# Weight slabs of a hybrid decoder layer: the first ones of each phase are issued ahead of the barrier that opens it

## The chip, the cores and the metric

The kernel runs on the 8 cores of one Trainium2 chip. Its time is the time on the device, in microseconds (us), of the slowest core.

## The reference

One layer of a decoder for 4 prompts of 2048 tokens (plus 16 meta tokens in front) and 128 running sequences of 4 new tokens. D_MODEL is 2048, the MLP is 8192 wide, all arrays are float32.

```python
h = rmsnorm(x, g_mix)
gate, x_lru, z, xbc, dt = split(h @ w_in)           # 2048, 2048, 2048, 3072, 32 columns
xl = causal_conv(x_lru)                             # width 4
r, i = sigmoid(xl @ lru_wa + b), sigmoid(xl @ lru_wx + b)      # per head of 128
a = exp(-8 * r * softplus(-lam)); hl = scan(a, sqrt(1 - a*a) * i * xl)
lru_out = rmsnorm(hl * gelu(gate), g_lru_out)
xs, B, C = silu(causal_conv(xbc))                   # 32 heads of 64, 4 groups, state of 128
y, ssd_state = ssd_chunked(xs, softplus(dt + bias), A, B, C)   # chunks of 128
ssd_out = group_rmsnorm((y + d_skip * xs) * silu(z), g_ssd_out)
x = x + concat(lru_out, ssd_out) @ w_out
x = x + square(relu(rmsnorm(x, g_mlp) @ w_up)) @ w_down
y = rmsnorm(x, g_final)
```

The outputs are y for the prompts and the sequences, and the recurrent, conv and SSM states of both.

## The kernel before

Each core owns one half of one prompt (1024 tokens) and 16 running sequences (64 tokens). The core of a second half needs the states at the end of the first half, so every core first runs the recurrent and the state-space part over the first half of its prompt (tensor `xp`, 1040 tokens) and keeps the states by a flag. Then it works on its own 1092 tokens (`xm`).

The work is a row of phases, all in one SBUF tensor called `arena` in the profile, whose space above a fixed part is laid out anew for each phase. Therefore a barrier stands between phases:

1. `norm_T` of `xp` (tokens to normed, transposed bf16), then the recurrent part of the first pass, eight slabs of 256 columns of `w_in`;
2. barrier 1, then the state-space part of the first pass: `ssd_dt` (32 columns and a chain of small steps on them), then per group two slabs for x and one for B;
3. barrier 2, then `norm_T` of `xm`, loads of the sequences' states, and the recurrent part with its gate, sixteen slabs;
4. barrier 3, then conv states by way of transposes, `ssd_dt`, and per group B, C, x and z slabs between the chunks;
5. barrier 4, then the sample phase: the 16 sequences' SSM states (1 MB each) are loaded, updated and stored, with no weight slab;
6. barrier 5, then the mixed activations `u` (four loads of 2.2 MB from `u_dram`) are normed and projected by `w_out`, in two token halves by four column blocks by four slabs; each tile gets its residual `xm` added and goes to `x1_dram`;
7. barrier 6, then the MLP, in two token halves: 32 slabs of `w_up` (2048 x 256) and 32 of `w_down` (1024 x 512) each.

All weight slabs go through one helper, `load_w`. It has three buffers (`NSLAB` is 3) of 128 x 4096 bf16 in the fixed part of the arena, so they lie outside what the phases lay out anew. It takes them in turn and issues one DMA on POOL's queue, which converts float32 to bf16 on the way. A load waits until the matmuls that read the same buffer three loads earlier are done, and everything behind it in POOL's queue waits too.

The order of all instructions is that of the Python program; `Sched` sorts them by engine and works out the semaphore waits from the keys that each operation reads and writes. `S.barrier()` adds, for each of the five engines, a wait for the last instruction of every other engine and for every DMA issued since the last barrier:

```python
                for i in dmas_since:
                    deps[i] = True
```

`lru_setup`, called behind barrier 2, issues two more loads on POOL's queue (`lru_wa`, `lru_wx`, 512 KB each in bf16), ahead of the phase's first slabs. In the program order POOL has nothing else to do but slab loads, except for a few masks at the start of the kernel and of the sample phase. The loads of `xp`, `xm`, `u_dram`, states and residual tiles, and all stores, are issued on SP's queue.

Of the kernel before, what the change touches and what calls it, by code (L numbers as in the profile page):

```python
# [217 lines left out]
def build(stage=99):  # L218
# [21 lines left out]
    w_out = din("w_out", [4096, D])  # L240
# [15 lines left out]
    with ExitStack() as st:  # L256
# [132 lines left out]
        wslab = [A.alloc([128, 4096], BF16) for _ in range(NSLAB)]  # L389
        wsi = [0]  # L390

        def load_w(src_ap_3d, kc, ncol):
            i = wsi[0] % NSLAB
            wsi[0] += 1
            v = wslab[i][:, 0:kc * ncol].rearrange("p (k n) -> p k n", k=kc)
            key = ("wslab", i)
            dma("pool", v, src_ap_3d, (), [key])
            return v, key

        def w_in_cols(c0, ncol):  # L400
            return w_in[:, c0:c0 + ncol].rearrange("(k p) n -> p k n", p=128)
# [270 lines left out]

        def ssd_dt(xkeys, tiles, chunks, main):
            dtT, dA, acum, decs, dg, decbc, tok = (Z[k] for k in ("dtT", "dA", "acum", "decs", "dg", "decbc", "tok"))
            ds_, dk = load_w(w_in_cols(O4, 32), 16, 32)
            for (c0, n) in tiles:
                bk, pk = nps()
                for kc in range(16):
# [128 lines left out]
                tt(hg, stp, bk[:, 0:512], ADD, [("stmp", s), pk], [("hT", g)])  # L807

        if stage >= 2:
            S.barrier()  # L810
            A.off = PH
            ssd_setup(False)
            ssd_dt(pre_keys, PT, PCH, False)
            for g in range(4 if stage >= 2.2 else 0):
                for sq in range(2):
                    sl, sk = load_w(w_in_cols(O3 + g * 512 + sq * 256, 256), 16, 256)
                    for j in range(2):
                        cc = sq * 2 + j
                        ssd_chan(sl, sk, j * 128, g * 4 + cc, Z["xs"][g % 2][:, cc, :], ("xs", g % 2, cc), PT, pre_keys, False)
                sl, sk = load_w(w_in_cols(O3 + 2048 + g * 128, 128), 16, 128)  # L820
                ssd_chan(sl, sk, 0, 16 + g, Z["Bs"][g % 2], ("Bs", g % 2), PT, pre_keys, False)
                for ci, (c0, q) in enumerate(PCH if stage >= 2.3 else []):
                    xw, kxw, Bt, kBt, _, _ = tok_major(g, ci, c0, q, False)
                    if stage < 2.4:
                        continue
                    state_update(g, ci, q, xw, kxw, Bt, kBt, ci == 0)
                    if ci == 0:
                        cp(hTm[:, g * 512:(g + 1) * 512], hT[:, g * 512:(g + 1) * 512], [("hT", g)], [("hTm", g)])
                if stage < 2.5:
                    continue  # L830
                hg, hm = hT[:, g * 512:(g + 1) * 512], hTm[:, g * 512:(g + 1) * 512]
                tt(hg, hg, hm, SUB, [("hT", g), ("hTm", g)], [("hT", g)])
                stt(hg, hg, cols[:, C_FLAG:C_FLAG + 1], hm, MUL, ADD, [("hT", g), ("hTm", g), "cols"], [("hT", g)])

        S.barrier()
        A.off = PH
        main_keys = norm_T(xm, NM, C_GMIX, xnT, "xnTm")
# [37 lines left out]

        pend = None
        for hq in range(8 if (stage < 2 or stage >= 3) else 0):
            gs_, gk = load_w(w_in_cols(hq * 256, 256), 16, 256)
            xs_, xk = load_w(w_in_cols(O1 + hq * 256, 256), 16, 256)
            tail_proj(xs_, xk, 256, hq * 256, main_keys)  # L880
            for hh in range(2):
                h = hq * 2 + hh
                ub = h % 2
                ur = L["uraw"][ub]
                bk, pk = nps()
                for kc in range(16):
                    mm(bk[:, 0:4], xs_[:, kc, hh * 128:(hh + 1) * 128], xnT[:, kc, 0:4], kc == 0, kc == 15, [xk, main_keys[0]], [pk])
                cp(ur[:, 3:7], bk[:, 0:4], [pk], [("uraw", ub, -1)], eng="act")
                sts = []
                for ti, (c0, n) in enumerate(MT + [ST]):  # L890
                    sample = ti == 2
                    bk, pk = nps()
                    for kc in range(16):
                        mm(bk[:, 0:n], xs_[:, kc, hh * 128:(hh + 1) * 128], xnT[:, kc, c0:c0 + n], kc == 0, kc == 15,
                           [xk] + tile_keys(main_keys, c0, n), [pk])
                    bg, pg = nps()
                    for kc in range(16):
                        mm(bg[:, 0:n], gs_[:, kc, hh * 128:(hh + 1) * 128], xnT[:, kc, c0:c0 + n], kc == 0, kc == 15,
                           [gk] + tile_keys(main_keys, c0, n), [pg])
                    if not sample:  # L900
                        cp(ur[:, 3 + c0:3 + c0 + n], bk[:, 0:n], [pk], [("uraw", ub, ti)])
                        st_ = lru_A(h, n, lambda k, ur=ur, c0=c0, n=n: ur[:, c0 + k:c0 + k + n], [("uraw", ub, ti), ("uraw", ub, ti - 1)])
                    else:
                        ue = uext[ub]
                        cp(ue[:, :, 0:3], lcT[:, h, :].rearrange("p (s k) -> p s k", k=3), ["lcT"], [("uext", ub)])
                        cp(ue[:, :, 3:7], bk[:, 0:64].rearrange("p (s t) -> p s t", t=4), [pk], [("uext", ub)], eng="act")
                        st_ = lru_A(h, 64, lambda k, ue=ue: ue[:, :, k:k + 4], [("uext", ub)], sample=True)
                    gsb = st_["T"]["gs"]
                    cp(gsb[:, 0:n], bg[:, 0:n], [pg], [st_["K"]("gs")], eng="act")
                    sts.append(st_)  # L910
                run_stages(sts)
                if pend is not None:
                    main_B(*pend)
                pend = (h, sts)
# [7 lines left out]
        dma("sp", o_slh, slh, ["tmp_h"], ["out_slh"])  # L922

        if stage >= 3:
            S.barrier()
            A.off = PH
            ssd_setup(True)
# [8 lines left out]
            def proj_units(g):  # L936
# [22 lines left out]
                        ssd_chan(sl, sk, j * 128, g * 4 + cc, xs[:, cc, :], ("xs", gb, cc), MT, main_keys, True)  # L959

                def uB():
                    sl, sk = load_w(w_in_cols(O3 + 2048 + g * 128, 128), 16, 128)
                    tail_proj(sl, sk, 128, 2048 + 2048 + g * 128, main_keys)
                    ssd_chan(sl, sk, 0, 16 + g, Bs, ("Bs", gb), MT, main_keys, True)

# [205 lines left out]

        HALVES = [[(0, 128), (128, 128), (256, 128), (384, 128)], [(512, 128), (640, 128), (768, 128), (896, 128), (1024, 64)]]
        PH_OUT = PH - NM * 16
        if stage >= 6:
            S.barrier()
            A.off = PH_OUT
            ubuf = A.alloc([128, 32, NU], BF16)
# [37 lines left out]
            for hf in range(2):  # L1215
                tiles = HALVES[hf]
                for fb in range(4):
# [3 lines left out]
                        EARLY["hkeys"] = mlp_norm(0)  # L1221
                    bks = [nps() for _ in tiles]
                    for kq in range(4):
                        sl, sk = load_w(w_out[kq * 1024:(kq + 1) * 1024, fb * 512:(fb + 1) * 512].rearrange("(k p) n -> p k n", p=128), 8, 512)
                        for kk in range(8):
                            kc = kq * 8 + kk
                            for ti, (t0, nt) in enumerate(tiles):
# [6 lines left out]
                        dma("sp", x1_dram[t0:t0 + nt, fb * 512:(fb + 1) * 512], x1t[i][0:nt], [("x1t", i)], [("x1d", hf, ti)])  # L1234

        if stage >= 7:
            S.barrier()
            A.off = PH_OUT
            hbuf = A.alloc([128, 64, 576], BF16)
# [6 lines left out]
            for hf in range(2):  # L1246
# [7 lines left out]
                    hkeys = mlp_norm(1)  # L1254
                Ntiles = [(0, 512)] + ([(512, 64)] if hf == 1 else [])
                for jq in range(32):
                    sl, sk = load_w(w_up[:, jq * 256:(jq + 1) * 256].rearrange("(k p) n -> p k n", p=128), 16, 256)
                    for jj in range(2):
                        j = 2 * jq + jj
                        for (c0, n) in Ntiles:  # L1260
# [115 lines left out]
```

How the kernel before makes its waits and increments, by code:

```python
        def run(eng, lst):  # L173
            for op in lst:
                for sem, val in op.waits:
                    eng.wait_ge(sem, val)
                if op.fn is not None:
                    inst = op.fn(eng)
                    if op.sig:
                        inst.then_inc(op.sem, 16 if op.dma else 1)
```

## Time and profile before

| | |
|---|---|
| median of 2 timed runs | 4386.54 us (4348.4 to 4424.67) |
| the profiled execution | 4243.44 us |
| its span, slowest core (core 4) | 4241.9 us |
| spans of the cores | 4180.2 to 4241.9 us |
| busy, of core 4's span | PE 66%, PE weight loads 31%, DVE 34%, ACT 22%, POOL 6% |
| DMA on POOL's queue (weights) | 226.77 MB, 43.3% of the 16 engines' time |
| DMA on SP's queue | 126.85 MB, 11.1% |

PE is TensorE, DVE VectorE, ACT ScalarE, POOL GpSimd and SP SyncE. Busy time is an average over phases with quite different limits, so the places around the barriers have to be read in the trace itself. Times in the rows are us from the start of the span. A row of the timeline says when a run of like instructions starts, how long it is, engine, line, operation, output<-input, shapes and number; in brackets is the idle time of the engine ahead of it and what ended it.

### The profile page before, as it was taken

What the parts mean: (1) busy time and instruction counts of PE and PEld (TensorE: products, weight loads), DVE (VectorE), ACT (ScalarE), POOL (GpSimd) and SP (SyncE); (2) the same over time, 40 slices, a digit from 0 to 9 for tenths busy, and PEclk for the clock granted to TensorE, in tenths of its full rate; (3) what the DMA queues carried; (4) which work ended last, traced back from release to release, by engine and by line L of the source; (5) the groups of instructions that cost most, each with busy time, mean ns of one, the idle gap of its engine ahead of it and who ended that gap; (6) DMA issues with size and microseconds to landing.
All of it is one profiled execution on the core that took longest, in us unless ns stands there. A gap on an engine that the chain in (4) does not pass through costs nothing.

```text
span 4241.9 us, 46530 instructions; the slowest of 8 cores (4180.2 to 4241.9 us)
## 1 busy us (share of the span) xinstructions
PE 2780.5 (66%) x16179; PEld 1331.7 (31%) x16448; DVE 1432.8 (34%) x2715; ACT 942.3 (22%) x1890; POOL 240.4 (6%) x247
## 2 busy tenths in 40 slices
PE   3555578286664497668235257754776994889996
PEld 2222234143332244334135122221232442444332
DVE  3444343444555335555555650010111003111001
ACT  2444323234444133333222000000111002110001
POOL 0000000000000000000000000000011110111000
PEclk9877779588887699789555578977888996999998
DMA  6210322622320344433137639845999996999664
GB/s 122 30 20 1 44 33 26 129 37 40 49 33 19 40 67 62 75 60 60 44 91 208 168 55 167 153 76 83 91 106 109 142 155 127 111 115 122 100 99 94
DMA packets 496365, 356.60 MB, mean 84 GB/s; under 512 B 69404, under 2 KB 470500, under 8 KB 491620
## 3 DMA queue, kind: packets, MB, share of 16 engines
q0 software_dynamic: 368160, 226.77, 43.3%
q1 hardware_dynamic: 127976, 126.85, 11.1%
q8 instruction: 135, 2.21, 0.2%
q14 instruction: 94, 0.77, 0.1%
HBM read 534.13 MB, written 46.22 MB: 137 GB/s over the span
## 4 chain that ended last, share of the span: by engine, by line
PE 40%; DMA 21%; DVE 20%; issue 9%; ACT 9%; DVEq 1%; SPq 1%; ACTq 0%; POOL 0%; POOLq 0%; another core or an unknown queue 0%
PE ps L329 39%; DVE arena L298 9%; DMA arena<-w_up 8%; ACT arena L317 6%; DVE arena L307 6%; DMA arena<-xm 5%; DMA s_ssd<-arena 2%; DMA arena<-ac_dram 2%; ACT L317 2%; DVE arena L302 2%; PE ps L332 1%; DVE arena L323 1%; DMA arena<-u_dram 1%; DVE arena L1194 1%; DVEq L176 1%
## 5 line engine op out<-in xcount | busy, mean ns | idle before, releaser
L329 PE MATMUL ps<-arena 128*128 128x512 bf16 (+6 forms) x15349 | 2656.0, 329 | 1059.7 <-DVE arena L298 347.0
L329 PEld LDWEIGHTS ps<-arena 128*128 128x128 bf16 (+2 forms) x15618 | 1222.8, 104 | 2491.5 <-issue 1567.4
L298 DVE TENSOR_TENSOR arena<-arena 128x512 f32<-128x512 f32 (+10 forms) x827 | 477.3, 581 | 1034.0 <-ACT arena L317 899.4
L317 ACT ACTIVATE arena<-arena 128x512 f32<-128x512 f32 (+11 forms) x473 | 311.8, 685 | 1368.9 <-DVE arena L326 977.7
L298 DVE TENSOR_TENSOR arena<-ps,arena 128x512 bf16<-128x512 f32 (+7 forms) x234 | 180.0, 792 | 929.1 <-PE ps L329 656.5
L307 DVE SCALAR_TENSOR_TENSOR arena<-arena 128x512 bf16<-128x512 f32 (+7 forms) x499 | 309.2, 627 | 403.5 <-ACT arena L317 360.2
L317 ACT ACTIVATE arena<-ps,arena 128x512 f32<-128x512 f32 (+3 forms) x573 | 283.5, 559 | 401.6 <-PE ps L329 397.3
L332 PE MATMUL ps<-arena 128*128 128x128 bf16 (+8 forms) x830 | 131.3, 334 | 367.6 <-DVE arena L302 247.3
L317 ACT ACTIVATE arena<-ps 128x512 f32<-128x512 f32 (+2 forms) x240 | 106.2, 471 | 743.1 <-PE ps L329 561.4
L332 PEld LDWEIGHTS ps<-arena 128*128 128x128 bf16 (+8 forms) x830 | 113.7, 174 | 384.3 <-issue 380.6
L321 ACT CAST arena<-ps 128x512 bf16<-128x512 f32 (+7 forms) x408 | 146.1, 390 | 394.4 <-PE ps L329 277.5
L335 POOL DMA_DIRECT2D arena<-w_in x62 | 70.9, 1148 | 1783.0 <-PE ps L329 1472.2
L302 DVE TENSOR_SCALAR arena<-arena 128x128 bf16<-128x128 bf16 (+5 forms) x376 | 126.1, 338 | 62.0 <-ACT arena L317 33.7
L298 DVE TENSOR_TENSOR arena<-arena,ps 128x512 f32<-128x512 f32 x160 | 110.2, 688 | 78.5 <-PE ps L329 58.0
L317 ACT ACT_TABLE_LOAD x71 | 91.1, 1283 | 137.3 <-PE ps L329 84.3
L335 POOL DMA_DIRECT2D arena<-w_up x64 | 73.1, 1142 | 673.6 <-PE ps L329 577.7
L565 DVE TENSOR_TENSOR_SCAN arena<-arena 128x512 f32<-128x512 f32 (+1 forms) x80 | 85.2, 1065 | 8.3
L335 POOL DMA_DIRECT2D arena<-w_down x64 | 55.9, 874 | 506.2 <-PE ps L329 506.2
L335 POOL DMA_DIRECT2D arena<-w_out x32 | 28.0, 876 | 662.2 <-PE ps L329 473.8
L321 ACT CAST arena<-arena 128x512 bf16<-128x512 f32 x32 | 19.8, 618 | 198.4 <-DVE arena L323 100.7
L323 DVE CAST arena<-ps 128x512 bf16<-128x512 f32 (+1 forms) x80 | 43.4, 585 | 28.7 <-PE ps L329 27.7
L323 DVE COPY arena<-ps 128x16 f32<-128x16 f32 (+7 forms) x116 | 29.2, 263 | 44.9 <-PE ps L332 34.9
(32 smaller groups left out, 152.6 us busy)
## 6 DMA issues: line engine op xcount, KB each, us to landing
arena<-w_up POOLq DMA_DIRECT2D x64, 1024.0 KB, 19.3
arena<-w_down POOLq DMA_DIRECT2D x64, 1024.0 KB, 9.5
arena<-w_in POOLq DMA_DIRECT2D x48, 1024.0 KB, 10.7
arena<-w_out POOLq DMA_DIRECT2D x32, 1024.0 KB, 15.3
arena<-ac_dram SPq DMA_DIRECT2D x32, 512.0 KB, 5.9
s_ssd<-arena SPq DMA_DIRECT2D x16, 1024.0 KB, 6.1
arena<-u_dram SPq DMA_DIRECT2D x4, 2176.0 KB
arena<-xp SPq DMA_DIRECT2D x8, 1024.0 KB, 10.0
```

Of the source, the lines that this page charges most:

```text
L176: eng.wait_ge(sem, val)
L298: S.add(eng, lambda e: e.tensor_tensor(out=out, in0=a, in1=b, op=op), r, w)
L302: S.add(eng, lambda e: e.tensor_scalar(out=out, in0=a, scalar1=s1, scalar2=None, op0=op0), r, w)
L307: S.add(eng, lambda e: e.scalar_tensor_tensor(out=out, in0=a, scalar=s, in1=b, op0=op0, op1=op1), r, w)
L317: S.add("act", lambda e: e.activation(out=out, in_=in_, func=func, **kw), r, w)
L321: S.add("act", lambda e: e.copy(out=out, in_=in_), r, w)
L323: S.add(eng, lambda e: e.tensor_copy(out=out, in_=in_), r, w)
L329: S.add("pe", lambda e: e.matmul(out, lhsT=lhsT, rhs=rhs, start=start, stop=stop), r, w)
L332: S.add("pe", lambda e: e.transpose(out=out, in_=in_, identity=ident), r, w)
L335: S.add(q, lambda e: e.dma_start(out=out, in_=in_), r, w, dma=True)
L565: S.dve(lambda e: e.tensor_tensor_scan(out=hs[:, 0:n], data0=ra[:, 0:n], data1=m[:, 0:n], initial=init, op0=MUL, op1=ADD), [K("ra"), K("m" ...
L1194: S.dve(lambda e: e.reciprocal(out=rstd, in_=rstd), ["rstd"], ["rstd"])
```

## The change

A dictionary `PREF` and a function `prefetch_w` are added. `prefetch_w` calls `load_w` and keeps the buffer under a tag; a later `load_w` with that tag returns it and issues nothing. Calls of `prefetch_w` stand ahead of five of the six barriers: one slab ahead of barrier 1, two ahead of barriers 2, 3, 5 and 6. Slab loads come in the same order and take the same buffers as before, and every byte is loaded once, as before. The two loads of `lru_setup` now come behind the phase's first two slabs.

```diff
+        PREF = {}
+        def prefetch_w(src_ap_3d, kc, ncol, tag):
+            PREF[tag] = load_w(src_ap_3d, kc, ncol)
-        def load_w(src_ap_3d, kc, ncol):
+        def load_w(src_ap_3d, kc, ncol, tag=None):
+            if tag is not None and tag in PREF:
+                return PREF.pop(tag)
             i = wsi[0] % NSLAB
...
-            ds_, dk = load_w(w_in_cols(O4, 32), 16, 32)
+            ds_, dk = load_w(w_in_cols(O4, 32), 16, 32, tag="dt")
...
         if stage >= 2:
+            prefetch_w(w_in_cols(O4, 32), 16, 32, "dt")
             S.barrier()
...
+        prefetch_w(w_in_cols(0, 256), 16, 256, ("g", 0))
+        prefetch_w(w_in_cols(O1, 256), 16, 256, ("x", 0))
         S.barrier()
...
         if stage >= 3:
+            prefetch_w(w_in_cols(O4, 32), 16, 32, "dt")
+            prefetch_w(w_in_cols(O3 + 2048, 128), 16, 128, ("B", 0))
             S.barrier()
...
         if stage >= 6:
+            prefetch_w(w_out_src(0, 0), 8, 512, ("wo", 0, 0, 0))
+            prefetch_w(w_out_src(1, 0), 8, 512, ("wo", 0, 0, 1))
             S.barrier()
...
         if stage >= 7:
+            prefetch_w(w_up_src(0), 16, 256, ("wu", 0, 0))
+            prefetch_w(w_up_src(1), 16, 256, ("wu", 0, 1))
             S.barrier()
```

The remaining lines of the diff only pass the tags at the calls of `load_w` (gate and x slabs, B slabs, `w_out`, `w_up`) and name the sources `w_out_src` and `w_up_src`.

## Rows read from the trace of the kernel before

**Rows 1.** List of cores: span and mean granted TensorE clock

```profile
core 4: 4241.9 us, clock 0.815
```

**Rows 2.** The page's 40 slices, busy tenths, PE and DMA engines

```profile
PE   3555578286664497668235257754776994889996
...
DMA  6210322622320344433137639845999996999664
```

**Rows 3.** Timeline around barrier 1

```profile
440.91 0.09 DVE L326 MEMSET arena<- 128x3 bf16 x2 [0.66 <-issue]
442.23 3.42 POOL L335 DMA_DIRECT2D arena<-w_in  x3 [167.31 <-issue]
...
448.66 9.60 PE L329 MATMUL ps<-arena 128*32 128x16 bf16 x48 [29.35 <-DMA arena<-w_in]
```

**Rows 4.** Timeline behind barrier 2

```profile
770.85 3.44 POOL L335 DMA_DIRECT2D arena<-w_in  x3
...
792.68 0.06 DVE L326 MEMSET arena<- 128x2 f32 x1
796.39 1.91 ACT L317 ACTIVATE arena<-arena 128x2048 bf16<-128x2048 f32 x1 [9.14 <-DMA arena<-xm]
...
857.50 4.03 PE L329 MATMUL ps<-arena 128*67 128x256 bf16 x32
```

**Rows 5.** The chain that ended last, around barrier 3: start, us, what

```profile
1401.09 11.76 DMA s_lru_h<-arena
...
1413.27 4.11 DMA arena<-st_ssd_conv
...
1419.62 6.53 DMA arena<-st_ssd_conv
```

**Rows 6.** Timeline behind barrier 4 and behind barrier 5

```profile
2178.43 0.66 POOL L1057 TENSOR_SCALAR_AFFINE_SELECT arena<-arena 64x16 f32<-64x16 f32 x1
...
2382.02 1.36 DVE L298 TENSOR_TENSOR arena<-arena 128x1088 bf16<-128x1088 bf16 x2 [19.06 <-DMA arena<-u_dram]
...
2396.08 1.36 DVE L298 TENSOR_TENSOR arena<-arena 128x1088 bf16<-128x1088 bf16 x2 [6.33 <-DMA arena<-u_dram]
```

**Rows 7.** DMA queues from 2366 to 2430: packets, MB, share of 16 engines

```profile
q1 hardware_dynamic: 4304, 9.18, 48.5%
q0 software_dynamic: 3120, 3.15, 32.0%
```

**Rows 8.** Windows: length, busy us PE PEld DVE ACT POOL, PEclk, DMA share, GB/s

```profile
2180.00:2190.00 10.00, 6.88 (x44) 6.24 (x43) 3.40 (x6) 3.63 (x17) 0.00 (x0) 0.50 0.10 14
2190.00:2200.00 10.00, 2.29 (x28) 1.74 (x28) 6.95 (x13) 2.56 (x9) 0.00 (x0) 0.50 0.70 194
...
2366.00:2382.00 16.00, 0.00 (x0) 0.00 (x0) 0.00 (x0) 0.00 (x0) 2.67 (x3) 0.50 0.87 201
2382.00:2396.00 14.00, 6.75 (x23) 2.23 (x24) 5.71 (x8) 0.00 (x0) 0.00 (x0) 0.62 1.08 243
```

**Rows 9.** Timeline around barrier 6

```profile
2868.45 0.87 POOL L335 DMA_DIRECT2D arena<-w_out  x1 [17.45 <-PE ps L329]
...
2925.73 0.68 DVE L298 TENSOR_TENSOR arena<-ps,arena 64x512 f32<-64x512 f32 x1 [6.46 <-DMA arena<-xm]
...
2932.45 3.42 POOL L335 DMA_DIRECT2D arena<-w_up  x3 [63.13 <-issue]
2953.74 9.54 PE L329 MATMUL ps<-arena 128*128 128x512 bf16 x31 [54.76 <-DMA arena<-w_up]
```

**Rows 10.** Windows around barrier 6 and in the two w_up stretches

```profile
2870.00:2899.00 29.00, 28.66 (x109) 9.16 (x111) 1.37 (x2) 0.00 (x0) 0.00 (x0) 1.00 0.35 64
2899.00:2932.00 33.00, 0.00 (x0) 0.00 (x0) 2.76 (x5) 0.00 (x0) 0.00 (x0) 0.58 0.37 64
...
3000.00:3290.00 290.00, 213.46 (x871) 90.72 (x890) 38.08 (x55) 32.84 (x55) 30.28 (x27) 0.87 1.00 103
...
3584.00:3874.00 290.00, 256.68 (x2014) 132.44 (x2045) 58.66 (x128) 45.27 (x127) 34.85 (x31) 0.97 1.05 113
```

More of the change, by code:

```diff
@@ L819, in build @@
                         ssd_chan(sl, sk, j * 128, g * 4 + cc, Z["xs"][g % 2][:, cc, :], ("xs", g % 2, cc), PT, pre_keys, False)
-                sl, sk = load_w(w_in_cols(O3 + 2048 + g * 128, 128), 16, 128)
+                sl, sk = load_w(w_in_cols(O3 + 2048 + g * 128, 128), 16, 128, tag=("B", g))
                 ssd_chan(sl, sk, 0, 16 + g, Z["Bs"][g % 2], ("Bs", g % 2), PT, pre_keys, False)
@@ L877, in build @@
         for hq in range(8 if (stage < 2 or stage >= 3) else 0):
-            gs_, gk = load_w(w_in_cols(hq * 256, 256), 16, 256)
-            xs_, xk = load_w(w_in_cols(O1 + hq * 256, 256), 16, 256)
+            gs_, gk = load_w(w_in_cols(hq * 256, 256), 16, 256, tag=("g", hq))
+            xs_, xk = load_w(w_in_cols(O1 + hq * 256, 256), 16, 256, tag=("x", hq))
             tail_proj(xs_, xk, 256, hq * 256, main_keys)
@@ L961, in uB @@
                 def uB():
-                    sl, sk = load_w(w_in_cols(O3 + 2048 + g * 128, 128), 16, 128)
+                    sl, sk = load_w(w_in_cols(O3 + 2048 + g * 128, 128), 16, 128, tag=("B", g))
                     tail_proj(sl, sk, 128, 2048 + 2048 + g * 128, main_keys)
@@ L1173, in build, with w_out_src, w_up_src @@
         PH_OUT = PH - NM * 16
+        def w_out_src(kq, fb):
+            return w_out[kq * 1024:(kq + 1) * 1024, fb * 512:(fb + 1) * 512].rearrange("(k p) n -> p k n", p=128)
+        def w_up_src(jq):
+            return w_up[:, jq * 256:(jq + 1) * 256].rearrange("(k p) n -> p k n", p=128)
         if stage >= 6:
+            prefetch_w(w_out_src(0, 0), 8, 512, ("wo", 0, 0, 0))
+            prefetch_w(w_out_src(1, 0), 8, 512, ("wo", 0, 0, 1))
             S.barrier()
@@ L1223, in build @@
                     for kq in range(4):
-                        sl, sk = load_w(w_out[kq * 1024:(kq + 1) * 1024, fb * 512:(fb + 1) * 512].rearrange("(k p) n -> p k n", p=128), 8, 512)
+                        sl, sk = load_w(w_out_src(kq, fb), 8, 512, tag=("wo", hf, fb, kq))
                         for kk in range(8):
@@ L1256, in build @@
                 for jq in range(32):
-                    sl, sk = load_w(w_up[:, jq * 256:(jq + 1) * 256].rearrange("(k p) n -> p k n", p=128), 16, 256)
+                    sl, sk = load_w(w_up_src(jq), 16, 256, tag=("wu", hf, jq))
                     for jj in range(2):
```

## The prediction

> **What bounds the kernel now.** I read the list of cores first: core 4 sets the span, 4241.9 us [rows 1], and everything below is its trace. The profiled execution took 4243.44 us, so 1.5 us lie around the span. The page's slices come next [rows 2]. PE is never the bound for the whole: it is half busy through the two recurrent and the two state-space phases, where the chain runs over DVE, ACT and short PE pieces, and near 9 tenths only in the last quarter. DMA is idle in much of the first half and at 9 tenths from slice 30 on, which is where the MLP's weights stream. So a weight load is a bound in two kinds of place: at a phase start, where everybody stands behind the barrier and the first slab is issued only then, and in the stretches in which the DMA engines have no idle time. The change touches both. I therefore went to the timeline around each of the five barriers ahead of which something is now issued, and asked what ended the last wait there. The sixth in the kernel, which I count as the fourth, stands ahead of the sample phase and has no slab behind it.
>
> **Barrier 1, recurrent to state-space, first pass.** DVE is through the barrier at 440.91 (a memset), POOL issues the 32-column slab at 442.23, and PE's first matmul starts at 448.66, its wait ended by that DMA [rows 3]. In the changed kernel the slab is the ninth load. POOL has by then stood idle for 167.31 us since its eighth load, and the buffer that the ninth takes comes free one slab's work after the eighth's did, so it has landed long before the barrier, and PE can start with DVE, near 441.1: 448.66 - 441.1 = 7.5 us. The DVE, ACT and PE chain of the 32 columns hangs on that matmul, so all of it moves. Bounds: 6.2 (POOL's issue to PE's start) to 7.5. I take 7.5. The one DMA instruction moved costs POOL some 1 us in a stretch in which it has nothing else to do.
>
> **Barrier 2, into the main recurrent phase.** Here the slabs are not what PE waits for: PE only begins to use them at 857.50, after the norm of nine token tiles, without a wait [rows 4]. Their cover is that norm, and it stays. What they do cost is DMA time beside the xm tiles: ACT starts its third tile at 796.39 after 9.14 us of idle that a load of xm ended, while DVE was done with the second tile at 792.68 [rows 4]. Two of the three slabs issued from 770.85 (and queued behind the two recurrent weight tables) go elsewhere; the third and the tables stay. If the tile is then in time, the gain is 796.39 - 792.9 = 3.5 us; if what stays is enough to delay it, nothing. I take 3, since two of the three slabs are most of the bytes. POOL's order changes too: the slabs now go ahead of the tables; nobody waits for the tables until after the norm.
>
> **Barrier 3, into the main state-space phase.** The barrier ends with a store of the recurrent state, 11.76 us, and then two loads of the conv state in series stand on the chain, 4.11 and 6.53 us [rows 5]. The slab of 32 columns is needed only behind them. The second load was 2.4 us slower than the first while slabs were in flight; two of three are now gone. Gain 0 to 2.4; I take 1.5.
>
> **Barrier 5, into the output projection.** The slabs that are moved (two of 1 MB in bf16) are needed by PE over 100 us later, so PE gains nothing from them directly. But they run beside the four loads of u, on which DVE waits: first at 2382.02, then 6.33 us for the second, at 2396.08 [rows 6]. In 64 us from the barrier on, the three slabs held the 16 DMA engines for 32.0% and u for 48.5% [rows 7]: 6.8 us of engine time a slab, and, with 0.87 to 1.08 busy [rows 8], no idle time to hide them in. If both removed slabs had run ahead of the second u load, it would land 13.7 us earlier; DVE however has 7.7 us of work on the first u load (2382.02 to 2389.75), so at most 2396.08 - 2389.75 = 6.3 us come out, plus what the first load gains. If the remaining slab still takes its turns beside the first u load, as one slab did before, the first gains nothing and the second one slab less something: 4 us. I take 4, with 0 to 11.
>
> They have to go somewhere, and this is the one barrier where that has a price. POOL reaches the two issues right behind its last mask at 2179.1 [rows 6], in the sample phase. DMA is at 0.10 for the next 10 us and then at 0.70 as the SSM states come in [rows 8]. Of 13.7 us of slab work some 9 fit into the hole; up to 4.7 us push the first states back, and the rest of that phase is paced by states. I take 2 us of cost, bounds 0 to 4.7. Net for barrier 5: +2, between -5 and +11.
>
> That is what a page of the Trainium skill warns of: DMA: Bandwidth & Descriptors (Issuing engines are not separate DMA queues) says that transfers from whatever issuer share the same 16 engines, so moving a transfer frees nothing unless the new place is idle. The same page of the Trainium skill (Queues, rings and completion order) has each engine alternate between queues by packet; by that rule the u queue gets only every second turn until the last slab is through, which gives the 4 us above rather than 11. The trace agrees in that u and the slabs both progress in the stretch; no row shows the turns.
>
> **Barrier 6, into the MLP.** The clearest one. The last add of the output projection starts at 2925.73, POOL issues three slabs of w_up at 2932.45, and PE starts at 2953.74, its wait ended by the first [rows 9]. PE has been idle since 2899 [rows 10], because the last five residual tiles are loaded, added and stored one behind the other. In the changed kernel the first two slabs take the buffers of the second and third slab of the last output block. The fourth was issued at 2868.45, when the first was used up [rows 9]; PE works at 28.66/109 = 0.263 us a matmul [rows 10], 40 to a slab, so the next two buffers fall free near 2879 and 2889.5, while DMA is at 0.35 to 0.37 [rows 10]. Both slabs have landed by about 2911 even at the 21.3 us that the first one took behind the barrier; the barrier opens at 2931.5. So its wait for them (a barrier here waits for every DMA issued before it, the new ones too) costs nothing, with 20 us to spare. What is late next is the third slab, still issued behind the barrier: at the same 21.3 us it lands at 2953, when PE has done the two it holds (2931.5 + 9.5 + 32 x 213.46/871 = 2949 [rows 9, 10]), a new wait of 4 us. Still it is two slabs further on at that moment.
>
> Whether that survives depends on what bounds the stretch: from 3000 to 3290 DMA is at 1.00, PE is busy 213 of 290 us, and 27 slabs are issued, 10.7 us each [rows 10]. The stretch ends with its last slab, so two slabs fewer to load behind the barrier are 2 x 10.7 = 21.5 us, and w_down behind it, where PE is full, just moves. The prefetch shares DMA with the residual loads, which are on the chain into the barrier: 0 to 3 us. I take 20.5, bounds 16 to 25.
>
> **Sum.** 7.5 + 3 + 1.5 + 2 + 20.5 = 34.5 us. The ends added up: 6 + 0 + 0 - 5 + 16 = 17 and 7.5 + 3.5 + 2.4 + 11 + 25 = 49. On the profiled execution that is 4243.4 - 34.5 = 4209, 0.8% less. The two timed runs are 4348.4 and 4424.67, median 4386.54, 3.4% above the profiled one. I take the same microseconds off the median, since the terms are waits and not shares: 4386.5 - 34.5 = 4352. The spread between those two runs is 1.7%, so about 2% is the least that a measurement of this kernel tells from no change, and the forecast is well inside it.
>
> **Rivals.** (a) Only the waits at the heads of phases go, not the DMA-bound ones: if w_up's rate is set by the turn of three buffers and not by the engines, PE starts early but catches up with the loads again, and the two slabs are given back by the end of the stretch. Then barrier 6 gives nearly nothing and the sum is 14 us: 4372. Against it is DMA at 1.00 with PE at 0.87 clock and 74% busy [rows 10]. (b) Slower: the rate of the w_up stream falls. It is not fixed: 10.7 us a slab in the first half, 290/31 = 9.35 in the second, both with DMA full [rows 10], and all eight cores draw on the memory at once. If starting two slabs ahead leaves the cores' streams lying worse on each other, and the second half runs at 10.7 as well, 32 x 1.35 = 43 us are lost against 34.5 gained: +9 us, 4395. It decides from 1.1 us a slab on. Nothing in the trace ties the rate to the start, though. (c) The change does not do what it says: slabs are prefetched but wait in POOL's queue behind something, or the barrier waits for them. Only at barrier 6 is it close, and there 20 us are left; it would cost that term and leave 14 us, as in (a).
>
> **Chances.** Forecast 0.68, (a) with (c) 0.17, (b) 0.15. All three lie within 2%. The times themselves scatter more than the cases differ: two runs lie 38 us either side of their median and the profiled one 143 below. From the ends 4338 and 4370 of the sum, (a) and (b), and that scatter, I take 4275 to 4415. Faster by over 2% (4299) needs the scatter to add some 50 us to the gain: 0.12. Slower by over 2% (4474) needs (b) and scatter together: 0.04. Within: 0.84.
>
> **What would show it.** In the changed profile: PE's first 32-column matmul within 1 us of DVE's memset behind barrier 1; the third xm tile not waited for; no wait on w_up ahead of PE's first MLP matmul, and instead one of some 4 us ahead of its third slab; the second u load some 4 us sooner behind its barrier; the first state of the sample phase up to 5 us later; the stretch from barrier 6 to w_down shorter by about 20 us. The forecast is wrong if the last is not there, or if the barrier into the MLP opens later by more than 3 us.

## The result and the profile after

The changed kernel takes 4229.84 us (median of 34 runs, 4205.19 to 4436.97), the kernel before, over more runs than the two shown ahead of the prediction, 4252.48 us (33 runs, 4224.39 to 4424.67). The ratio is 0.995, 95% interval 0.9934 to 0.9966: about 21 us, or 14 to 28, less. In part of the executions of either kernel a half of the chip shows a lower granted clock (0.74 to 0.80 in place of 0.82) and the time is some 100 us longer; the ratio leaves these out, and the two timed runs that I set out from (4348.4 and 4424.67, median 4386.54), whose cores are not on record, belong with them by their times (29 such executions of the kernel before, all above 4289 us) and above all others (42, up to 4267 us). The forecast was 34.5 us less, and 4352 us. The gain has the sign of the forecast and three fifths of its size; the forecast time is 122 us too high, since it set out from these two runs.

The profiled execution after took 4227.06 us; its slowest core is core 3 (core 4 before, [rows 1]). List of cores, span and mean granted clock:

```profile
core 3: 4225.5 us, clock 0.816
core 4: 4204.5 us, clock 0.817
...
core 7: 4172.4 us, clock 0.821
```

The page's slices, PE and DMA, look as before [rows 2] but for single digits, none of which can be put down to the change.

```profile
PE   3555678276654498568235257856778975889996
...
DMA  6210423431320243433147539838999995998664
```

So the places have to be read one by one. All rows that follow are of core 3. Timeline around barrier 1, which answers to [rows 3]:

```profile
438.40 0.09 DVE L326 MEMSET arena<- 128x3 bf16 x2 [0.73 <-issue]
439.07 9.84 PE L329 MATMUL ps<-arena 128*32 128x16 bf16 x48 [22.35 <-DVE arena L326]
439.66 2.28 POOL L335 DMA_DIRECT2D arena<-w_in  x2 [124.23 <-PE ps L329]
```

PE starts 0.67 us after DVE's memset, where it was 7.75 us, and two slabs are issued behind the barrier in place of three. Timeline behind barrier 2, which answers to [rows 4]:

```profile
759.88 1.14 POOL L335 DMA_DIRECT2D arena<-lru_wa  x1 [35.05 <-DVE arena L326]
...
762.14 1.16 POOL L335 DMA_DIRECT2D arena<-w_in  x1
...
782.25 0.06 DVE L326 MEMSET arena<- 128x2 f32 x1
785.59 1.91 ACT L317 ACTIVATE arena<-arena 128x2048 bf16<-128x2048 f32 x1 [8.76 <-DMA arena<-xm]
```

One slab behind the two tables instead of three, and the third token tile is as late as ever: ACT still waits 8.76 us for it (9.14 before). The chain around barrier 3, to [rows 5]:

```profile
1389.07 13.29 DMA s_lru_h<-arena
1402.87 7.64 DMA arena<-st_ssd_conv
...
1412.74 3.79 DMA arena<-st_ssd_conv
```

The second conv load has become fast (3.79 in place of 6.53 us) but the first slow (7.64, was 4.11), and the store in front of the barrier, which the forecast did not look at, took 13.29 in place of 11.76 us; why is taken up below. Timeline behind barriers 4 and 5, to [rows 6]:

```profile
2171.19 1.80 POOL L335 DMA_DIRECT2D arena<-w_out  x2
...
2184.15 1.15 PE L329 MATMUL ps<-arena 64*64 64x64 bf16 x14 [3.37 <-DVE arena L298]
2188.30 1.47 DVE L298 TENSOR_TENSOR arena<-arena 64x512 f32<-64x512 f32 x2 [3.20 <-DMA arena<-ac_dram]
2191.86 1.15 PE L329 MATMUL ps<-arena 64*64 64x64 bf16 x14 [6.56 <-DVE arena L298]
...
2376.15 1.36 DVE L298 TENSOR_TENSOR arena<-arena 128x1088 bf16<-128x1088 bf16 x2 [15.45 <-DMA arena<-u_dram]
...
2388.46 1.36 DVE L298 TENSOR_TENSOR arena<-arena 128x1088 bf16<-128x1088 bf16 x2 [4.56 <-DMA arena<-u_dram]
```

The same third group in the trace of the kernel before, core 4:

```profile
2196.43 1.14 PE L329 MATMUL ps<-arena 64*64 64x64 bf16 x14 [3.27 <-DVE arena L298]
```

The slabs go out right behind the masks of the sample phase. The price is 3.2 us on the mean of the cores (table below), most of it not at the states: PE's third group of small matmuls waits 6.56 us in place of 3.27, for a decay row (`Rb_s`, read from `ac_dram`) whose small load now stands beside the slabs. From the barrier to the first work on a state it is 27.6 us on every core in the five profiles without these slabs and 29.7 to 30.4 (means of the cores) in the nine with them: 2.4 of the 3.2 us. In the projection the two loads of u leave DVE idle for 15.45 and 4.56 us, before for 19.06 and 6.33. For the first load that compares two different cores and not two kernels: over all cores of all profiles DVE starts on it 12.8 to 13.1 us behind the barrier without the slabs and 12.5 to 12.9 with them. On the second it starts at 26.2 to 27.3 us without and at 22.4 to 24.0 with, 3.2 us sooner. Timeline around barrier 6, to [rows 9]:

```profile
2865.58 1.14 POOL L335 DMA_DIRECT2D arena<-w_up  x1 [9.37 <-PE ps L329]
2876.15 1.14 POOL L335 DMA_DIRECT2D arena<-w_up  x1 [9.43 <-PE ps L329]
...
2911.84 1.14 POOL L335 DMA_DIRECT2D arena<-w_up  x1 [34.55 <-issue]
2912.11 22.55 PE L329 MATMUL ps<-arena 128*128 128x512 bf16 x96 [26.23 <-issue]
2941.75 8.62 PE L329 MATMUL ps<-arena 128*128 128x512 bf16 x29 [7.09 <-DMA arena<-w_up]
```

The two slabs are issued as their buffers fall free, 46 and 36 us ahead of the barrier, and PE starts with the barrier, works off three slabs in a row and stands for 7.09 us at the fourth (on the eight cores the first such wait comes between the third and the sixth slab).

**The places over all profiles.** One core of one execution scatters by more than these effects. So I took the same events from every profiled execution of this study on all eight cores, and the mean of the cores. The columns are us: from the start to PE's first 32-column matmul (1), from there to the first table load behind barrier 2 (1-2), from one barrier to the next by the first DMA issued or memset behind it (2-3 to 5-6), from barrier 6 to the 32nd w_up issue, those ahead of the barrier counted (6-32), and from there to the end.

```
                slabs ahead of      1    1-2    2-3    3-4    4-5    5-6   6-32    end
before          none            445.9  320.0  639.5  764.4  193.8  547.8  295.6  1001.3
before_again    none            445.9  319.8  636.6  764.2  194.7  544.0  300.3   997.6
only_mlp        6               445.3  319.6  637.1  764.0  193.7  541.7  270.9  1007.5
no_mlp          1 2 3 5         440.4  321.1  641.1  763.5  197.2  539.4  300.7  1008.1
after           1 2 3 5 6       440.9  320.9  643.8  764.9  197.8  540.6  294.0  1003.9
after_again     1 2 3 5 6       440.4  321.2  642.1  764.6  196.0  542.1  281.1   996.4
no_wout         1 2 3 6         440.0  321.1  643.1  765.0  194.9  546.4  277.2   993.6
no_dt           2 3 5 6         446.1  320.0  641.4  763.5  197.9  544.2  283.6   995.7
no_b3           1 2 5 6         440.3  321.1  641.9  763.2  197.8  537.0  283.2   997.0
half_matmuls    1 2 3 5 6       439.8  320.7  643.2  767.2  196.8  540.9  287.4  1030.6
half_bytes      1 2 3 5 6       440.9  321.0  644.7  763.5  196.7  543.1  204.9   997.1
dt_and_mlp3     1, three at 6   440.3  321.2  641.2  764.3  194.1  551.0  286.3  1002.6
all_and_mlp3    1 2 3 5, 3 at 6 440.6  321.1  643.1  765.6  197.8  550.6  287.1  1003.3
resid_early     1 2 3 5 6       440.7  320.7  643.6  765.5  198.5  478.0  279.5   999.4
```

### The profile page after: what moved, and what is told of

Read it like the earlier page. It is cut to its first block, busy times and chain, and to the rows that moved or that the text cites. A ratio compares the mean times of both kernels' runs of the same rounds, so it can differ in the third digit from the quotient of the medians.

```text
span 4225.5 us, 46814 instructions; the slowest of 8 cores (4172.4 to 4225.5 us)
## 1 busy us (share of the span) xinstructions
PE 2814.3 (67%) x16448; PEld 1334.5 (32%) x16448; DVE 1431.5 (34%) x2715; ACT 942.7 (22%) x1890; POOL 240.2 (6%) x247
## 3 DMA queue, kind: packets, MB, share of 16 engines
q1 hardware_dynamic: 127976, 126.85, 10.9%
## 4 chain that ended last, share of the span: by engine, by line
PE 40%; DMA 21%; DVE 20%; ACT 9%; issue 8%; DVEq 1%; SPq 1%; ACTq 0%; POOLq 0%
PE ps L329 39%; DVE arena L298 9%; DMA arena<-w_up 8%; ACT arena L317 6%; DVE arena L307 6%; DMA arena<-xm 5%; DMA s_ssd<-arena 2%; DMA arena<-ac_dram 2%; ACT L317 2%; DVE arena L302 2%; PE ps L332 1%; DVE arena L323 1%; DVE arena L1213 1%; DVEq L176 1%; DVE arena L572 1%
## 5 line engine op out<-in xcount | busy, mean ns | idle before, releaser
L329 PE MATMUL ps<-arena 128*128 128x512 bf16 (+7 forms) x15618 | 2688.7, 330 | 1002.0 <-DVE arena L298 333.9
```

Source lines behind the costliest of these rows:

```text
L329: S.add("pe", lambda e: e.matmul(out, lhsT=lhsT, rhs=rhs, start=start, stop=stop), r, w)
```

## The experiments

**Theories.** In the first profile after, counted from barrier 6, PE starts the MLP 16.1 us sooner (mean of the cores), but the 32nd w_up issue comes only 1.6 us sooner: the stretch 6-32 is as long as before. Theory A: the stream of slabs bounds the stretch, the head start of two slabs is kept, and this profile caught a slow stream. Theory B: it is given back in the stretch, and the 21 us come from elsewhere.

**after_again: the changed kernel once more.** No edit.

> The changed kernel once more, for a second profile of it and as the yardstick of this chip. Mean over the eight cores of the stretch from barrier 6 (SP's issue of g_final) to the 32nd w_up issue: 295.6 us before and 294.0 in the first profile after, though PE starts 16.1 us sooner. Theory A (the w_up stretch is bound by its DMA rate, the two slabs ahead are kept, and the first profile after merely caught a slow stream): this profile shows about 275 us. Theory B (given back: the stretch ends when the shared stream of slabs ends, whatever the head start): again 290 to 297. Time against before: 0.995 in both, since that was measured.

6-32 is 281.1 us, between what the two theories wanted, and the timed ratio 0.9951 (0.9933 to 0.9969). The stretch scatters by 13 us between two executions of one kernel, so a single profile decides nothing there.

**only_mlp and no_mlp: the barrier 6 part alone, and all but it.**

```diff
 # no_mlp
-            prefetch_w(w_up_src(0), 16, 256, ("wu", 0, 0))
-            prefetch_w(w_up_src(1), 16, 256, ("wu", 0, 1))
             S.barrier()
```

only_mlp leaves out the calls ahead of the other four barriers instead.

> Only the two w_up slabs are issued ahead of barrier 6; the other four places are as before. Theory A: about 16 to 20 us of the gain are here, ratio 0.996, and the stretch from barrier 6 to the 32nd w_up issue is near 275 us. Theory B: under 5 us, ratio 0.999 to 1.000, stretch 290 to 297 us, with PE's first MLP matmul 16 us sooner all the same.

> Everything but the two w_up slabs. What barriers 1, 2, 3 and 5 bring: by the first profiles, -5 at barrier 1, 0 to -1 at barrier 2, +4 between barriers 2 and 3 (scatter, I hold, since nothing in that stretch was changed but its first loads), +4 in the sample phase and -7 in the output projection, some 4 us in all. Theory A: ratio 0.999. Theory B: the 21 us that were measured must be here in the main, ratio 0.995 to 0.996.

only_mlp: ratio 0.9972 (0.9949 to 0.9995), 6-32 270.9 us. no_mlp: ratio 1.0002 (0.9962 to 1.0042), 6-32 300.7 us. So theory A holds as far as the stretch goes: the head start is kept. That the other four places bring nothing together is less sure than this: no_mlp's interval is 17 us wide to either side, and in the same series of runs the changed kernel's median (4200.9 us, of the 8 executions that its ratio uses) is 10 us below only_mlp's (4210.8, of 10). By places, below, they come to nothing.

**before_again: the kernel before once more.** No edit.

> The kernel before, unchanged, for a second profile of all its places. Two profiles have no w_up slab ahead of barrier 6 (295.6 and 300.7 us from barrier 6 to the 32nd w_up issue), six have two of them (271.0 to 294.0, mean 281.1). If the head start is kept, as theory A has it, this one is at 293 or more. If the difference is scatter of the stream, it may come out at 285 or less. Barrier 4 to 5 near 194 (197 in all with the w_out slabs), barrier 5 to 6 near 545, barrier 2 to 3 near 638.

300.3 us. The three profiles with no slab ahead of barrier 6 lie at 295.6, 300.3 and 300.7 us (mean 298.8), the seven with two and with whole slabs and matmuls at 270.9 to 294.0 (mean 281.4). The difference is 17.4 us; the one value near the others is that of the first profile after. The other three stretches that the expectation names came as expected within 1.5 us.

**half_matmuls and half_bytes: what bounds the stretch.** The first runs half of the matmuls on whole slabs, the second all matmuls on half slabs; both leave the MLP's first token half computed otherwise than the reference. In half_bytes the source `w_up_half` is rows 0 to 1023, the matmuls of the first half read chunk `kc % 8`, and the two slabs ahead of the barrier are halved too; these lines are left out here.

```diff
 # half_matmuls
-                            for kc in range(16):
...
+                            KN = 8 if hf == 0 else 16
+                            for kc in range(KN):
...
 # half_bytes
-                    sl, sk = load_w(w_up_src(jq), 16, 256, tag=("wu", hf, jq))
+                    if hf == 0:
+                        sl, sk = load_w(w_up_half(jq), 8, 256, tag=("wu", hf, jq))
+                    else:
+                        sl, sk = load_w(w_up_src(jq), 16, 256, tag=("wu", hf, jq))
```

> The changed kernel, but in the MLP's first token half each w_up slab is used for only half of its matmuls (the first 8 of 16 k-chunks), so the MLP's first half is not what the reference computes; loads are the same. PE then needs about 3.5 us a slab in place of 7. If the w_up stretch is bound by the load stream itself, barrier 6 to the 32nd w_up issue stays near 270 to 285 us. If it is the turn of three buffers (landing about 20 us plus PE's 7, over 3, is 9 us a slab), it falls to about (20 + 3.5)/3 = 7.8 us a slab, near 235 us.

> The changed kernel, but in the MLP's first token half each w_up slab loads only its first 1024 rows (half the bytes) and PE runs all 16 k-chunks on them, so the MLP's first half is not what the reference computes. If bytes or packets set the rate, a slab takes about 5 us, PE's 7.07 us becomes the bound, and barrier 6 to the 32nd w_up issue is 29 x 7.1 plus a few, about 210 us. If a fixed latency sets it, it stays above 250 us.

Windows of core 0 inside the stretch, after, then half_matmuls, then half_bytes; columns as in [rows 8]:

```profile
3000.00:3190.00 190.00, 138.86 (x552) 57.73 (x551) 23.54 (x34) 20.31 (x34) 19.40 (x17) 0.82 0.94 92
```

```profile
3000.00:3190.00 190.00, 87.57 (x292) 32.45 (x291) 25.29 (x37) 21.79 (x37) 20.58 (x18) 0.75 1.00 101
```

```profile
2930.00:3090.00 160.00, 160.00 (x743) 72.57 (x742) 31.88 (x46) 27.46 (x46) 20.16 (x23) 1.00 0.70 76
```

With half of PE's work gone, 18 slabs are issued in 190 us as against 17, DMA stays full, and 6-32 is 287.4 us: PE does not bound it, nor does the turn of three buffers, by which it would have fallen to about 235 by the estimate above. With half the bytes PE is busy all the time, DMA falls to 0.70, and 6-32 is 204.9 us, PE's own time. The load stream bounds the stretch, and rival (a) of the prediction is refuted in its mechanism too. One thing about half_matmuls stays unexplained: its last column is some 22 us longer than any other, all of it in the w_up slabs of the second token half, which the edit leaves as they were (393 us from the 33rd to the 64th issue, 362 to 373 in the others).

**no_wout: all but barrier 5's two slabs.**

```diff
-            prefetch_w(w_out_src(0, 0), 8, 512, ("wo", 0, 0, 0))
-            prefetch_w(w_out_src(1, 0), 8, 512, ("wo", 0, 0, 1))
             S.barrier()
```

> Everything but the two w_out slabs ahead of barrier 5. If these two slabs push the SSM states back, the stretch from barrier 4 to barrier 5 (mean of the cores 193.8 us before, 197.8 after) is back at 194, and if they free DMA time for the u loads, the stretch from barrier 5 to 6 (547.8 before, 540.6 after) is back near 547. The two nearly cancel, so the time is that of the changed kernel within 4 us. Rival: the sample phase's +4 was scatter, and then this kernel is 5 to 7 us slower than the changed one.

Ratio 0.9967 (0.9938 to 0.9995), not told apart from the changed kernel's, though its median is 8 us above it in the same series of runs (4209.1 against 4200.9, 8 executions each), which the places below do not explain. By places, over the table: 4-5 is 193.7 to 194.9 us in the five profiles without these slabs (mean 194.2) and 196.0 to 198.5 in the nine with them (mean 197.4), +3.2 us. 5-6, leaving out the two kernels with three slabs at barrier 6 and resid_early, is 541.7 to 547.8 without (four, mean 545.0) and 537.0 to 544.2 with (seven, mean 541.0), -4.0 us. By places it is an exchange at about one to one.

**dt_and_mlp3 and all_and_mlp3: a third slab ahead of barrier 6.**

```diff
             prefetch_w(w_up_src(1), 16, 256, ("wu", 0, 1))
+            prefetch_w(w_up_src(2), 16, 256, ("wu", 0, 2))
             S.barrier()
```

dt_and_mlp3 has besides it only the slab ahead of barrier 1.

> Only two places: the 32-column slab ahead of barrier 1, and three (not two) w_up slabs ahead of barrier 6; nothing ahead of barriers 2, 3 and 5. The third w_up buffer falls free when the last matmul of the output projection ends, some 30 us before barrier 6 opens, so it should land in time. By theory A the third slab brings up to another 10 us: barrier 6 to the 32nd issue near 265 us against 271 to 294 with two slabs. Barriers 2, 3 and 5 brought nothing net in the traces so far, so leaving them out costs nothing: ratio 0.993 to 0.995. By theory B ratio 0.998.

> The changed kernel with three in place of two w_up slabs ahead of barrier 6. Theory A: 5 to 10 us less than the changed kernel, ratio against before 0.993, and the barrier not later (208.5 to 2911 mean, as with two). Rival: the third slab, issued at PE's end, runs beside the residual loads on which the barrier hangs and makes it open later by what it brings: ratio 0.995, the stretch from barrier 5 to 6 longer by 3 to 8 us.

(In the second the lower number of the bracket should read 2908.8.) Ratios 0.9979 (0.9939 to 1.002) and 0.9972 (0.9945 to 0.9999): no better than with two, and the 5 to 10 us less that the third slab was expected to bring in both did not come. The rival came true. Adds of the residual in the last block of all_and_mlp3, core 0, on DVE:

```profile
2897.67 0.69 DVE L298 TENSOR_TENSOR arena<-ps,arena 128x512 f32<-128x512 f32 x1 [8.14 <-DMA arena<-xm]
2908.15 0.69 DVE L298 TENSOR_TENSOR arena<-ps,arena 128x512 f32<-128x512 f32 x1 [9.78 <-DMA arena<-xm]
2913.08 0.69 DVE L298 TENSOR_TENSOR arena<-ps,arena 128x512 f32<-128x512 f32 x1 [4.24 <-DMA arena<-xm]
```

The third slab goes out at 2890.17, when PE is done and the residual loads, one behind the other, are the whole chain. The two adds in its shadow wait 8.14 and 9.78 us, the next one 4.24. 5-6 is 551.0 and 550.6 us, 6 to 10 us longer, and 6-32 is not shorter than with two (286.4 and 287.0, mean of those 281.4). The first two slabs cost little because they fall under PE's matmuls, not because the barrier is far: the five adds ahead of the barrier take 20.9 us with no slab ahead of it (mean of the cores, three profiles), 23.0 with two (eight) and 29.1 and 30.3 with three.

**no_dt and no_b3: where the stretch 2-3 loses 5 us.** It is 637.7 us (mean of three) with nothing ahead of barriers 1 to 3 and 643.1 (eight) with all three, though nothing in its body is changed; the expectation for no_mlp had still put this down to scatter.

```diff
 # no_dt, ahead of barrier 1
-            prefetch_w(w_in_cols(O4, 32), 16, 32, "dt")
 # no_b3, ahead of barrier 3
-            prefetch_w(w_in_cols(O4, 32), 16, 32, "dt")
-            prefetch_w(w_in_cols(O3 + 2048, 128), 16, 128, ("B", 0))
```

> The changed kernel without the slab ahead of barrier 1. In seven profiles with it (mean of the cores) PE's first 32-column matmul is 5.2 us sooner, but barrier 1 to 2 is 1.3 us longer and barrier 2 to 3 2 to 5 us longer (641.1 to 644.7 against 639.5 and 637.1), because the store of the recurrent state behind which barrier 3 stands takes 11 to 14 us on average in place of 9. Theory: that store is slow where the two cores of a pair (0 and 1, 2 and 3, ...) issue it within some 8 us of each other, and the slab ahead of barrier 1 brings the cores of a pair closer. Then here: first matmul near 445.6, barrier 2 to 3 near 639, the store's wait 8.5 to 10 us, and all in all the time of the changed kernel within 2 us. Rival: the longer stretch comes from the slabs ahead of barriers 2 and 3 (more DMA beside the tables or the last head); then it stays at 642 to 644 here and the kernel loses 5 us against the changed one.

> The changed kernel without the two slabs ahead of barrier 3. The wait behind the store of the recurrent state is 7.6 and 14.2 us for the later and the earlier core of a pair in no_dt, and 6.5 and 12 in the kernel before. If the slabs ahead of barrier 3 are what adds one to two us to it, the shorter waits here are near 6.5 again and the mean is 1.5 us below that of the changed kernel (13.5 and 12.4). Rival: the slabs ahead of barrier 2 or nothing of the change does it, and then the shorter waits stay at 7 to 8.

Most of it sits in the wait behind the recurrent state's store ahead of barrier 3. Below, for each pair of cores (0 and 1, 2 and 3, 4 and 5, 6 and 7), the distance between their issues of the scattered p_lru_h store, and the time from the s_lru_h issue to barrier 3 on either core, us:

```
before          12.7: 11.9  6.5   12.7:  6.5 10.2   12.4: 12.2  6.5    4.9: 11.6 11.5   mean  9.6
before_again    12.4:  6.2 10.0   13.1:  6.2  8.1   13.7:  7.5  6.2   11.5:  6.1 12.5   mean  7.9
only_mlp        12.3:  6.1 10.3   14.6:  5.9  8.0   12.7:  6.3  8.6    0.2: 11.9 10.4   mean  8.4
after            8.3: 15.5  7.6    4.0: 14.3 13.8    4.4: 14.2 13.7    3.3: 14.6 14.1   mean 13.5
after_again      1.3: 15.5 11.8    2.9: 11.2 14.6   11.4: 13.6  7.0    3.2: 10.8 14.4   mean 12.4
no_dt           13.5:  7.6 14.2   12.5: 14.2  7.6   13.4: 13.9  7.7   12.0:  7.6 14.6   mean 10.9
no_b3            4.0: 12.4 11.8    5.8: 10.2 12.3    2.8: 13.1 11.9    4.0: 12.3 12.3   mean 12.0
dt_and_mlp3      4.3: 10.0 12.5    0.3: 13.0 11.6   11.7:  6.6 13.8   11.3:  6.6 12.9   mean 10.9
```

Where a pair is more than 11 us apart, one of its cores waits 6 to 8 us; where it is closer than 6, neither falls below 10. The short wait is that of the core which issues first (the expectation for no_b3 has it the other way round): on the other the s_lru_h store follows as little as 0.5 us behind p_lru_h and not 6.5. Counted from the p_lru_h issue to barrier 3, over all 14 profiles, the two groups do not touch: 12.4 to 15.4 us on every core of the 22 pairs more than 11 us apart, 16.4 to 22.9 on every core of the 28 closer than 6.

Without the slab ahead of barrier 1 (before, before_again, only_mlp, no_dt) 14 of 16 pairs are more than 11 us apart; with it 3 of the 16 listed, and 8 of 40 over all ten profiles that have it. That slab does bring the cores of a pair together: its landing behind the barrier cost them unequal times (4.1 to 6.4 us from POOL's issue to PE's start). Without it the mean distance in a pair grows from 2.9 us at DVE's memset behind barrier 1 to 4.6 at PE's first matmul and 5.6 at barrier 2; with it it stays at 2.3, 2.3 and 2.2. Why the remaining distance then grows to 11.5 and 5.6 us at the store, no run shows.

But the expectation for no_dt came true only in part: its wait is 10.9 and not 8.5 to 10, the stretch 641.4 and not 639 (its ratio, 0.9964 with 0.994 to 0.9988, is not told apart from the changed kernel's). The slab ahead of barrier 1 alone (dt_and_mlp3) gives 641.2, those ahead of 2 and 3 alone (no_dt) 641.4, and 3.5 and 3.7 us do not simply add up to the 5.4 of all three. That the slabs ahead of 2 and 3 have a part of their own fits the short waits: 6.6 and 6.7 in dt_and_mlp3, which lacks them, 5.9 to 6.5 without any slab ahead of barriers 1 to 3, and 6.7 to 7.8 in the kernels that have them. Without the slabs of 3 the mean is 12.0, within the scatter of the eight profiles with all three (11.5 to 13.9), and since all its pairs are close its short waits say nothing. How much belongs to which of the two stays open.

**resid_early: what the profile pointed to.** The 33 us ahead of barrier 6 in which PE is idle [rows 10] are residual loads issued one by one between adds and stores, and the same chain ends each of the other seven column blocks; at three of them PE waits 5.6 to 9.5 us for an add (first profile after, core 3).

```diff
-            xres = [A.alloc([128, 512], F32) for _ in range(3)]
+            xres = [A.alloc([128, 512], F32) for _ in range(5)]
...
                     bks = [nps() for _ in tiles]
+                    for ti, (t0, nt) in enumerate(tiles):
+                        dma("sp", xres[ti][0:nt], xm[4 + t0:4 + t0 + nt, fb * 512:(fb + 1) * 512], (), [("xres", ti)])
...
-                        dma("sp", xres[i][0:nt], xm[4 + t0:4 + t0 + nt, fb * 512:(fb + 1) * 512], (), [("xres", i)])
```

> The changed kernel, and the residual tiles of the output projection are loaded at the start of their column block (five buffers in place of three) and not one behind the other between its adds and stores. Barrier 5 to 6 took 541 to 546 us, with PE idle for about 32 us ahead of barrier 6 and for 5 to 10 us a tile at the ends of the other seven blocks. Expected 60 to 120 us less in that stretch, ratio against before 0.97 to 0.98. Rival: the projection is bound by its w_out loads and the residual loads cost the same DMA time wherever they stand; then under 30 us, and ratio 0.99.

Ratio 0.9828 (0.9764 to 0.9892, from four executions), and 5-6 is 478.0 us, 63 less, at the lower end of what was expected. DVE and POOL, core 0, ahead of barrier 6:

```profile
2842.14 1.89 DVE L298 TENSOR_TENSOR arena<-ps,arena 128x512 f32<-128x512 f32 x3 [35.65 <-PE ps L329]
2846.12 0.69 DVE L298 TENSOR_TENSOR arena<-ps,arena 128x512 f32<-128x512 f32 x1 [2.10 <-DMA x_dram<-arena]
2847.47 0.68 DVE L298 TENSOR_TENSOR arena<-ps,arena 64x512 f32<-64x512 f32 x1 [0.66 <-DMA x_dram<-arena]
```

```profile
2822.51 1.14 POOL L335 DMA_DIRECT2D arena<-w_up  x1 [9.37 <-PE ps L329]
2833.07 1.14 POOL L335 DMA_DIRECT2D arena<-w_up  x1 [9.43 <-PE ps L329]
2854.37 1.14 POOL L335 DMA_DIRECT2D arena<-w_up  x1 [20.16 <-issue]
```

Five adds take 6 us in all (mean of the cores 7.1, 23.0 with the residuals loaded between them), and no add waits for a residual. This kernel is faster than both others: its interval ends at 0.9892, where the changed kernel's begins at 0.9933. Whether it is faster than the kernel before by 2%, the four executions do not decide.

## Why the prediction was right and wrong

**The time itself.** "I take the same microseconds off the median" is the step that failed. From the profiled execution the forecast was 4209; the changed kernel's median is 4229.84. From the median of two runs, 143 us above the profiled one, it was 4352, and the range began at 4275. The gap of 3.4% stood in the text and was taken for scatter around the median, where it was a sign that the two timed runs were not like the profiled one: the kernel before has its median at 4252.48 over 33 runs. Set out from the profiled execution, the same sum would have been off by 21 us.

**The size.** 34.5 us were forecast, 21 (14 to 28) measured; the terms, by the table, mean of the cores:

- Barrier 1, 7.5: right in mechanism. -5.4 us on the mean, since core 4 had the longest of these waits. Of it 1.2 us are lost in the stretch behind. (The lower bound, from POOL's issue to PE's start, is 6.4 by the rows and not 6.2.)
- Barrier 2, 3: nothing. With two slabs less the third token tile is as late as before (8.76 against 9.14 us of idle). Whether the two tables and the last slab hold it up or its own load does, no run shows. The term rested on the count of bytes, and two slabs are not most of them but half: 2 of 4 MB in bf16 with the tables. The end "nothing" was the true one.
- Barrier 3, 1.5: nothing at the conv loads, 3-4 is as long as before. In its place 2-3 became 5.4 us longer (4.2 of it in the wait behind the s_lru_h issue), which no term had. The forecast asked what stands behind each barrier and not what stands ahead of it on the neighbouring core.
- Barrier 5, 4 less 2: 4.0 less 3.2. The sizes hold. The first u load gained next to nothing and the second 3.2 us, as argued; the price is paid in the main by a small load of decay rows, not by the states.
- Barrier 6, 20.5: 17.4. All that was argued came: both slabs out as their buffers fall free, the barrier not later, the stream of slabs as the bound. The residual adds beside them take 2 us longer, inside the 0 to 3 that were allowed for it. The wait foreseen at the third slab came in this trace at the fourth.

Together -5.4 + 1.2 + 5.4 + 0.3 (3-4) + 3.2 - 4.0 - 17.4 = -16.7 us, inside the measured interval. The last column is left out: it is 993.6 to 1008.1 us with whole slabs and matmuls and shows no order by kernel. So the term at barrier 6 is nearly the whole gain, and the 14 us of the other four were oversized: what they brought and what they cost come out even.

**Rivals.** (a) is refuted by only_mlp, no_mlp and the two half kernels. (b): the stream's rate does scatter, 271 to 294 us for one and the same work, but not with the change: in the second token half, of which (b) speaks, the 33rd to the 64th w_up issue take 365 to 373 us without slabs ahead of barrier 6 and 362 to 371 with two. (c) did not occur; with three slabs the barrier did open later, though by the residual loads and not by its wait for the slabs. The change lies within 2%, as was held most likely.

## What to carry to other kernels

In this kernel a prefetch ahead of a barrier paid where the loads behind the barrier bound the stretch; there each slab ahead was worth its share of the stream (17.4 us for two slabs, at 9 to 10 us a slab), and elsewhere one load's landing at most. It must land under work that does not wait for the DMA engines: the third slab, issued when small loads were the whole chain, cost 6 to 10 us and brought nothing that the two profiles show. What a barrier is worth is also set by what stands ahead of it: here a slab moved ahead of barrier 1 brought neighbouring cores closer together and lengthened the wait for a store ahead of barrier 3. And before sizing an effect of some 20 us in a kernel of 4200, set the timed runs beside the profiled one: if they differ by more than the effect, find out which of the two the result will be compared with.

## What the runs showed of the hardware

- The 8 KB store of p_lru_h has 2048 elements of 4 bytes. Barrier 3 opens 12.4 to 15.4 us behind its issue where the other core of the pair issues its own more than 11 us apart, and 16.4 to 22.9 us where it does so within 6 us. That the two cores disturb each other is inferred from these distances, which no pair contradicts; no run shows by what path, and since none leaves the store out, that it is this store which holds up what is behind it is argued and not shown.
- The w_up stream, same bytes, same work, scatters from 270.9 to 294.0 us over 30 slabs between executions, 8%. PE does not set its pace: halving the matmuls left it at 287.4 us, while halving the bytes brought it to 204.9.
- The small residual loads (256 KB) land later beside a slab: they kept DVE waiting 8.14 and 9.78 us with the third w_up slab in flight and 4.24 us behind it.
